# Joint units at a norm: matmuls on x times scale before the root is known, in the mixers' PSUM banks

**Profile.** One profiled execution on the slowest core, in us unless ns is written; L12 is line 12 of the kernel. 1 busy time (PEld: TensorE's weight loads), 2 busy tenths in 40 slices (PEclk: granted clock), 3 DMA queues, 4 the chain that ended last, 5 costly groups with the idle time before them and its releaser, 6 DMA issues.

```text
span 1433.7 us, 20178 instructions
## 1 busy us (share of the span) xinstructions
PE 1349.9 (94%) x7702; PEld 1296.8 (90%) x7702; DVE 1058.4 (74%) x1853; ACT 651.9 (45%) x1031; POOL 155.8 (11%) x179
## 2 busy tenths in 40 slices
PE   5899999999997999999979999999999799999995
PEld 4798788899997999999969988899999799999995
DVE  5789877578756999999966787626877588888332
ACT  4643444544446444542345335454444654454331
POOL 0066000000310000000111800000021100000001
PEclk8999999999998999999989999999999999999998
DMA  9456434322343455557734562332224244444431
GB/s 364 135 203 216 153 127 160 126 89 89 104 129 105 163 163 175 165 180 249 261 133 132 182 229 74 102 105 89 76 94 131 98 157 153 138 156 129 132 122 44
DMA packets 58289, 208.94 MB, mean 146 GB/s; under 512 B 6737, under 2 KB 8913, under 8 KB 56785
## 3 DMA queue, kind: packets, MB, share of 16 engines
q1 hardware_dynamic: 55648, 197.52, 41.4%
q0 software_dynamic: 2544, 10.14, 2.0%
HBM read 203.95 MB, written 3.68 MB: 145 GB/s over the span
## 4 chain that ended last, share of the span: by engine, by line
PE 64%; DVE 22%; issue 6%; ACT 6%; DMA 1%; POOL 1%; SPq 0%; ACTq 0%; DVEq 0%; POOLq 0%
PE acc L787 19%; PE acc L789 18%; PE acc L788 18%; DVE wl L1423 6%; DVE junk_ffn L1477 4%; PE mix L1020 2%; PE mix L998 2%; DVE cv L1549 2%; DVE cv L1551 2%; DVE junk_front L1477 1%; ACT cv L1141 1%; PE mix L925 1%; DVE gates L1588 1%; DMA head<-in_whead_dram 1%; ACT wh L1102 1%
## 5 line engine op out<-in xcount | busy, mean ns | idle before, releaser
L787 PE MATMUL acc<-hh,wh 128*128 128x386 f32 x1600 | 561.7, 351 | 27.1 <-DVE hl L1428 21.2
L789 PE MATMUL acc<-hh,wl 128*128 128x386 f32 x1600 | 549.4, 343 | 0.0
L788 PE MATMUL acc<-hl,wh 128*128 128x386 f32 x1600 | 548.8, 343 | 0.0
L1423 DVE TENSOR_TENSOR wl<-raw,wh 128x1024 fp32r<-128x1024 f32 (+1 forms) x280 | 344.1, 1230 | 160.9 <-ACT wh L1102 158.8
L1102 ACT ACTIVATE wh<-raw 128x1024 fp32r<-128x1024 f32 (+1 forms) x280 | 291.1, 1041 | 149.6 <-PE acc L789 149.6
L787 PEld LDWEIGHTS acc<-hh,wh 128*128 128x128 f32 x1600 | 306.5, 192 | 38.1 <-issue 22.4
L788 PEld LDWEIGHTS acc<-hl,wh 128*128 128x128 f32 x1600 | 308.4, 193 | 2.7
L789 PEld LDWEIGHTS acc<-hh,wl 128*128 128x128 f32 x1600 | 307.1, 192 | 0.0
L787 PE MATMUL acc<-ah,wh 128*128 128x386 f32 x352 | 119.3, 339 | 0.0
L788 PE MATMUL acc<-al,wh 128*128 128x386 f32 x352 | 119.2, 339 | 0.0
L789 PE MATMUL acc<-ah,wl 128*128 128x386 f32 x352 | 119.1, 338 | 0.0
(11 more groups left out here) (233 smaller groups left out, 1591.6 us busy)
## 6 DMA issues: line engine op xcount, KB each, us to landing
raw<-in_wstream_dram SPq DMA_DIRECT2D x248, 512.0 KB, 3.6
rawm<-in_wstream_dram SPq DMA_DIRECT2D x80, 512.0 KB, 3.9
raw<-in_wstream_dram SPq DMA_DIRECT2D x32, 448.0 KB, 3.4
head<-in_whead_dram SPq DMA_DIRECT2D x8, 1024.0 KB, 13.9
crow<-in_cvec_rows_dram POOLq DMA_DIRECT2D x2, 1024.0 KB, 7.2
out_y_dram<-gates POOLq DMA_DIRECT2D x8, 193.0 KB, 2.7
prm<-in_par_dram POOLq DMA_DIRECT2D x2, 591.5 KB, 4.9
x<-in_xs_dram SPq DMA_DIRECT2D x1, 1024.0 KB, 8.3
```

Source lines behind the costliest of these rows:

```text
L787: mm(out, sh, mhi, start=start, stop=False)
L788: mm(out, sh, mlo, start=False, stop=False)
L789: return mm(out, sl, mhi, start=False, stop=stop)
L1423: tt(wl[:, s, 0:n], raw[:, raw_slot(u), 0:n], wh[:, s, 0:n].bitcast(F32), ALU.subtract).then_inc(lo_done, 1)
```

**Starting point.**

| what | value |
|---|---|
| median of three runs | 1437.7 us |
| profiled execution, its own time and its span | 1435.48 us, 1433.7 us |
| busy PE / VectorE / ScalarE / GpSimd | 1349.9 / 1058.4 / 651.9 / 155.8 us |
| VectorE low part of a weight block (L1423) | 280 times, mean 1230 ns |
| VectorE modulation product (L1477, ffn), two for each block | 88 halves, mean 1273 ns |
| VectorE taps of the convolution (L1549, L1551) | 104 each, mean 617 and 619 ns |
| ScalarE bank to cv ahead of the taps (L1199) | 104, mean 663 ns |
| ScalarE table load and silu rows (L1171) behind the norm of layer 0's FFN | 1.28 us, 2 x 1.06 us |
| chain that ended last | PE 64%, DVE 22%, issue 6%, ACT 6% |
| idle PE until DVE hl (L1428) / until POOL sqa (L605) | 21.2 us in 6 / 14.4 us in 4 |
| PE clock in 434-463, 730-760, 1124-1152 us; in 463-730 us | 0.82, 0.77, 0.82; 1.00 |

**Task.**

```python
def rmsnorm(x, g):
    y = x * lax.rsqrt(jnp.mean(x * x, axis=-1, keepdims=True) + EPS)
    return y * g

h  = rmsnorm(x, norm1_g) * (1 + sc1) + sh1      # then h @ w_in: pool, attention and SSD mixers, gates
x  = x + g1 * (merged @ w_out)
h2 = rmsnorm(x, norm2_g) * (1 + sc2) + sh2
up = dwconv_centred(h2 @ ffn_w_up, ffn_conv_w, ffn_conv_b)
x  = x + g2 * ((silu(up_gate) * up_val) @ ffn_w_down)
```

**Modification.** At the last three norm points of the layers (all but the kernel's first) the three joint units no longer take the normed tiles. In the turns of OUT and DOWN ScalarE and VectorE also form the high and low part of x times scale for each tile as soon as it is updated; the two gap columns hold the shifts. The joint units run on these, into the banks mix5, mix6 and mix7, tile group by tile group (STEPS), with the sum of squares as a matmul before the third unit's first tiles. Meanwhile the normed tiles are made as before for the units that follow (tiles 1, 3 and 5 with the scale and the shift in two-operand VectorE instructions), each into hh and hl once the joint step that reads them is done. The weights of units 3, 4 and 5 behind the norm are split at the end of that, before anything is done with the joint banks. Then, in the turn of each joint unit, VectorE multiplies its bank by rs and adds the shift column (rescale), after which ScalarE and the taps go on as before. The last squared tile goes to the ones matmul directly, not by GpSimd. The silu rows of the conditioning vector move from the FFN's norm to UP unit 6. In layer 0, 14 modulation blocks still lie under UP (units 7 to 40, spacing 2.6, before 2 to 41, spacing 3), 18 under DOWN (before 22) and in layer 1 16 under the first mixers' units (before 12).

```diff
 def mod_places():
-    tiles = [(l, m) for l in range(DEPTH) for m in range(MODT)][MOD_HEAD:]
+    scales, shifts = range(KT, 2 * KT), range(KT)
+    tiles = [(0, m) for m in range(MOD_HEAD, MODT)] + [(1, m) for m in (*scales, *shifts, *range(MOD_HEAD, MODT))]
-    units += [(0, UP0 + 3 * i + 2) for i in range(14)] + [(0, DOWN0 + i) for i in range(22)]
-    units += [(1, MIX0 - 12 + i) for i in range(12)] + [(1, UP0 + 5 * i + 4) for i in range(MODT - MOD_G2)]
+    units += [(0, UP0 + 7 + 13 * i // 5) for i in range(14)]
+    units += [(0, u) for u in range(DOWN0, NU - 1) if UNITS[u][2] < 2 or u < DOWN0 + 6]
+    units += [(1, u) for u in FRONT] + [(1, UP0 + 4 * i + 8) for i in range(MODT - MOD_G2)]
...
+STEPS = ((0, 1), (2,), (3,), (4,), (5,), (6, 7))
+EARLY = {0: 6, 1: 3}
+BY_DVE = (1, 3, 5)
...
# TensorE
             def mean_squares(l, i, nth):
                 misc_turn(l, i)
-                pe.wait_ge(sq_sum, KT * nth)
-                mm(mz, ones, sqa[:, :], start=True, stop=True).then_inc(misc_done, 1)
+                pe.wait_ge(sq_sum, (KT - 1) * (nth + 1))
+                mm(mz, ones, sqa[:, :], start=True, stop=False)
+                pe.wait_ge(sq_done, KT * (nth + 2))
+                mm(mz, ones, th[:, (KT - 1) % 2, :], start=False, stop=True).then_inc(misc_done, 1)
...
+            def joint(l, nth):
+                u0 = UP0 if nth else 0
+                banks = (mix5, mix6, mix7)
...
+                pe.wait_ge(scaled_lo, scaled_count(l, nth, EARLY[0]))
+                for n, ks in enumerate(STEPS):
+                    if n == len(STEPS) - 1:
+                        pe.wait_ge(scaled_lo, scaled_count(l, nth, KT - 1))
+                    for i in range(JOINT):
+                        if n == 0:
+                            wait_lo(pe, l * NU + u0 + i)
+                            if i == JOINT - 1:
+                                mean_squares(l, M_N2 if nth else 0, 2 * l + nth - 1)
+                        for k in ks:
+                            last = product(i, k)
...
# ScalarE
+            def norm(l, nth):
+                u0 = UP0 if nth else 0
+                for n, ks in enumerate(STEPS):
+                    for j in ks:
+                        if j in BY_DVE:
+                            act.wait_ge(h_full, count(l, NFULL, (F_N2 if nth else F_N1) + j))
+                            act.wait_ge(joint_step, step_count(l, nth, n))
+                            for v, (a0, a1) in enumerate(SEGS):
+                                last = af(hh[:, j, a0:a1], cv[:, j % 2, a0:a1], ACT.Identity,
+                                          bias=mod[:, (3 * KT if nth else 0) + j, v:v + 1])
+                            last.then_inc(h_hi, 1)
+                        else:
+                            affine(l, nth, j)
+                            if n < len(STEPS) - 1:
+                                act.wait_ge(joint_step, step_count(l, nth, n))
+                                high(l, None, hh[:, j, :], cv[:, j % 2, :])
+                ahead(l, u0)
+                for j in STEPS[-1]:
+                    act.wait_ge(unit_used, count(l, NU, u0 + JOINT - 1))
+                    high(l, None, hh[:, j, :], cv[:, j % 2, :])
+                ahead(l, u0 + 1)
+                ahead(l, u0 + 2)
+            def scaled(l, nth, j):
...
+                for v, (a0, a1) in enumerate(SEGS):
+                    last = af(hh[:, j, a0:a1], x[:, j, a0:a1], ACT.Identity, scale=scale[:, j, v:v + 1])
+                last.then_inc(scaled_hi, 1)
...
             def evac(l, g):
...
+                if joint_group(l, g):
+                    act.wait_ge(rescaled, rescaled_count(l, g))
...
# VectorE
+            def low_scaled(l, nth, j):
...
+                for v, (a0, a1) in enumerate(SEGS):
+                    last = stt(out=hl[:, j, a0:a1], in0=x[:, j, a0:a1], scalar=scale[:, j, v:v + 1],
+                               in1=hh[:, j, a0:a1].bitcast(F32), op0=ALU.mult, op1=ALU.subtract)
+                last.then_inc(scaled_lo, 1)
+            def rescale(l, g):
+                bank = bank_of(l, g)
+                step.then(nc.vector.tensor_copy(wsh[:, :], bank[:, LAT:CTX0]))
+                step.then(tt(bank[:, 0:T], bank[:, 0:T], rs[:, :], ALU.mult))
+                for v, (a0, a1) in enumerate(SEGS):
+                    ts(bank[:, a0:a1], bank[:, a0:a1], wsh[:, v:v + 1], None, ALU.add)
+                nc.vector.memset(bank[:, LAT:CTX0], 0.0).then_inc(rescaled, 1)
...
                 for u in range(NU):
                     if u == UP0:
-                        norm(l, 1, SP_N2)
+                        norm(l, 1)
+                    if u == ROWS_FFN:
                         rows_silu(l + 2, crow, junk_ffn)
...
                         if GROUPS[g][0] in (XBC, UP):
                             group_done(dve, l, g)
+                            if joint_group(l, g):
+                                rescale(l, g)
                             taps(l, g)
...
-                    if u not in (0, UP0) and not last_update:
+                    if not early(l, u) and not last_update:
                         ahead(l, u)
```

More of the change, by code:

```diff
@@ L85 @@
 PREP = DOWN0 + MOD_HEAD + 2
+SCALES_DONE = DOWN0 + 1
+ROWS_FFN = UP0 + 6
+STEPS = ((0, 1), (2,), (3,), (4,), (5,), (6, 7))
+EARLY = {0: 6, 1: 3}
+BY_DVE = (1, 3, 5)
 MIX0 = U_OF[(ZZ, 0, 0)]
@@ L210, in scan_task, with scaled_count, shifted_count, step_count @@
     return y_ if rest == 0 and 0 <= y_ < NY else None
+def scaled_count(l, nth, j):
+    return (2 * l + nth - 1) * (KT + 1) + j + (j >= EARLY[nth]) + 1
+def shifted_count(l, nth):
+    return (2 * l + nth - 1) * (KT + 1) + EARLY[nth] + 1
+def step_count(l, nth, i):
+    return (2 * l + nth - 1) * (len(STEPS) - 1) + i + 1
+def early(l, u):
+    return u in range(UP0, UP0 + JOINT) or u == 0 or l > 0 and u < JOINT
+def joint_group(l, g):
+    kind, j = GROUPS[g]
+    return j < JOINT and (kind == UP or kind == XBC and l > 0)
+def rescaled_count(l, g):
+    kind, j = GROUPS[g]
+    return (2 * l + (kind == UP) - 1) * JOINT + j + 1
 def count(l, per, i):
@@ L439, in build @@
         rs_ready = sem("rs_ready")
+        scaled_hi = sem("scaled_hi")
+        scaled_lo = sem("scaled_lo")
+        shift_ready = sem("shift_ready")
+        joint_step = sem("joint_step")
+        rescaled = sem("rescaled")
         h_full = sem("h_full")
@@ L595, in _, with sum_square @@
             nc.gpsimd.memset(cpad[:, :, :], 0.0).then_inc(zeroed, 1)
-            def sum_square(j, base):
-                pool.wait_ge(sq_done, base + j + 1)
+            def sum_square(j, n):
+                if j == KT - 1:
+                    return
+                pool.wait_ge(sq_done, KT * (n + 1) + j + 1)
                 if j == 0:
@@ L667, in _ @@
                 if l:
-                    group_done(pool, l - 1, G_OF[(OUT, KT - 1)])
+                    pool.wait_ge(mod_used, sum(lu[0] < l for lu in MODS))
                 else:
@@ L800, in open_bank @@
                 def open_bank(g):
-                    if g >= BANKS:
+                    if g >= BANKS and not joint_group(l, g - BANKS):
                         group_read(pe, l, g - BANKS)
+                    elif g >= 2 * BANKS:
+                        group_read(pe, l, g - 2 * BANKS)
+                    elif l and g == JOINT:
+                        group_read(pe, l - 1, NG - 1)
                     return acc[g % BANKS]
@@ L841, in unit @@
                     bank = open_bank(g)
-                    first = SP_MG if (kind, j) == (OUT, 0) else None
+                    first = SP_MG if (kind, j) == (OUT, 0) else SP_N2 if u == UP0 + JOINT else SP_N1 if l and u == JOINT else None
                     srch, srcl = (mh, ml) if kind == OUT else (hh, hl)
@@ L845, in unit @@
                         if first is not None:
-                            pe.wait_ge(h_lo, count(l, NSPLIT, first + k))
+                            pe.wait_ge(h_lo, count(l, NSPLIT, first + (k if kind == OUT else max(k, STEPS[-2][-1]))))
                         w1, w2 = blk(k)
@@ L850, in unit, with first_joint @@
                 last.then_inc(unit_used, 1)
[L852 to L857, removed]
-                for i in range(JOINT):
[L859 to L863, removed]
+            def first_joint():
+                pe.wait_ge(crow_ready, 2)
+                for i in range(JOINT):
+                    wait_lo(pe, i)
                 def product(i, k):
-                    s = (l * NU + u0 + i) % NHL
-                    return three(banks[i][:, 0:T], wh[:, s, P * k:P * k + P], wl[:, s, P * k:P * k + P], hh[:, k, :],
+                    return three(acc[i][:, 0:T], wh[:, i, P * k:P * k + P], wl[:, i, P * k:P * k + P], hh[:, k, :],
                                  hl[:, k, :], k == 0, k == KT - 1)
                 for k in range(KT - 2):
-                    if l == 0 and u0 == 0 and k in (2, 4):
+                    if k in (2, 4):
                         shift_pair(k // 2 + 1)
```

(154 more changed lines are left out.)

20 lines of the change are left out of this document (13 added, 7 removed).

**Outcome.** The edit cost 0.78% of the run time.

The changed kernel takes 1448.6 us (median of four runs, 1446.9 to 1452.2) against 1437.8 us before (1435.9 to 1442.4): 0.8% longer, ratio 1.0078 with a 95% interval of 1.0053 to 1.0104. The profiled executions lie farther apart than the medians, 1449.5 and 1435.5 us, spans 1447.7 and 1433.7.

A forecast was written before the change was run, and what follows sets the result against it. TensorE was taken to bound the kernel, with VectorE becoming the bound right behind the norms. UP +8, DOWN -3.5, layer 1's norms +1 and +3.5, and the end -1 were summed to +8: 1445 us, range 1424 to 1455.

The forecast's parts named there:

- the joint units would start at once and end near 447 us: Layer 0's FFN norm: the 72 joint matmuls fill TensorE's idle time, ending near 447 instead of 456 us.
- unit 3's weights would be split only near 451 us and unit 6's low part come at about 473: Behind layer 0's FFN norm: VectorE's chains of 4.7 to 5.3 us, three times, delay the weights; TensorE idles 9 us.
- The table load of 1.3 us: Behind the norm: a table load of 1.3 us, added to VectorE's three joint-unit chains ahead of unit 6's low part.
- TensorE's clock may fall again: Behind the norm: TensorE's 9 us of idling may lower its clock again, costing 1.7 us.
- in layer 0 VectorE already just kept TensorE's pace under UP: Layer 0's UP stage: silu rows (5 us) and one more modulation block now fall behind unit 6, costing +8 us.
- DOWN would give back 3.5 us by four blocks less: Layer 0's DOWN, VectorE busy 93 of 95 us: loses four blocks, gains eight low parts of 0.75, -3.5 us.
- the mixers' norm of layer 1 would net +1: Layer 1's norm before the mixers: a net cost of +1 us.
- layer 1's FFN norm would cost 3.5 us by the silu rows: Layer 1's norm before UP: +3.5 us, by the silu rows.
- the end would gain 1 us: End of the kernel: -1 us by the direct last square.

**Why the prediction was right, and where its steps missed.**

The time rose to 1448.6 us, 10.8 more than before, where 1445 had been forecast with a range of 1424 to 1455. The main cause is the one named: the rescale of the joint banks and the waits it makes, a serial chain on VectorE ahead of the next weights, gives back more than the early start of the joint units brings. Without the rescale the kernel took 1423.0 us, 25.6 less, and was 1.0% (15 us) faster than before. With only the modulation blocks and silu rows moved it took 1436.9, the same as before. The forecast's sum was +8 us; the stretches of the profiled executions add up to +14.0, the medians lie 10.8 apart.

- **That the joint units would start at once and end near 447 us** held: 434.4 to 448.7 us, where they had ended at 456.6.
- **That unit 3's weights would be split only near 451 us and unit 6's low part come at about 473, as before the change, so that TensorE idles for 9 us** held: VectorE began the two at 451.6 and 472.1, unit 3's first matmul came at 452.9 and unit 6's at 473.3, behind waits of 4.2 and 5.3 us. The parts were an estimated 1.5 us for the rescale (1.55 measured), 0.8 for the evacuation behind it (0.80). The table load of 1.3 us that the sum added was not exposed: VectorE's two taps ran beside it, and the wait for tanh stayed at 0.59 us.
- **That TensorE's clock may fall again, at 1.7 us** held in kind: the granted clock was 0.76, 0.85 and 0.90 of full speed in the windows from 449 to 490 us, 1.00 before and after. Behind each wait some 15 matmuls started 0.32 us apart and not 0.18, about 4.5 us in all (estimate from these starts). The kernel before had two such runs at the same norm, about 3.5 us, so some 1 us was added. The lower of the two levels is 1.2 GHz, the full one 2.4. The Trainium skill, "TensorE: Matmul & The Clock Gate", section "What's actually happening", says that the slow state is the default and activity releases it; in this trace it came back with each of the two waits, and full speed returned while TensorE was at work.
- **That in layer 0 VectorE already just kept TensorE's pace under UP, so that the silu rows and one more modulation block behind unit 6 would cost their full time: +8 us by the end of UP** held for VectorE, whose first update of DOWN came 7.6 us later, but not for TensorE. TensorE ended UP 5.8 us later, counted from the end of OUT, and 2.4 of these were there when it ended unit 6, where the forecast's norm came out near nothing: the early start gave 8.0 us, and the waits and the slow matmuls behind it took some 10.5. Only 3.3 us came behind unit 6. With nothing but the blocks and rows moved TensorE lost 4.2 us there, but it had come to unit 6 2.6 us sooner, since the rows no longer stood ahead of unit 3's weights, and the stretch up to the next norm was as long as before (297.1 us). Nor was keeping pace yet being the bound: with about 28 us of VectorE's work taken out under UP the kernel before took 1436.5 us against 1436.6, no change, while the changed kernel's distance to it fell from 10.8 to 6.0 us, with 5.4 us less in layer 0's stretch.
- **That DOWN would give back 3.5 us by four blocks less** was mis-sized: the last update of DOWN was 6.1 us late, so it gave back 1.4. The first two groups of three weight blocks still hold three modulation blocks each beside the added low parts, and the lateness first grew to 8.5 us. TensorE's own delay stayed at 5.8 to 5.9 us from the first block of DOWN to the last.
- **That the mixers' norm of layer 1 would net +1** missed. The norm itself cost 1.6 us, close enough. What the sum left out is a VectorE-heavy stretch behind it: four more modulation blocks between U and Z, 3.1 us, in the changed kernel and, the same, with only the blocks and rows moved. A further 1.4 us fell in the mixers' stretch, where the granted clock was 0.94 from 870 to 960 us against 0.98 before.
- **That layer 1's FFN norm would cost 3.5 us by the silu rows** came out at 2.9 in sum, near by luck, for the cause was another: with only the blocks and rows moved the stretch was 2.3 us shorter than before, and without the rescale it was 7.2 us shorter than in the changed kernel. The cause is the rescale chain here too.
- **That the end would gain 1 us** by the direct last square held: 1.1.

The order of VectorE's work and its amount are two separate causes. With all of it kept and the weights of unit 6 split behind the second joint unit's taps, the kernel took 1439.9 us, 8.6 less, no faster than before the change; each of layer 1's two norms lost 3 us of its cost, and layer 0 none (303.6 us against 303.0), because there VectorE had no slack to work the delay off.

Not settled: how much of the mixers' 1.4 us belongs to the change. One execution of each was profiled, and this stretch ranged over 283.1 to 286.5 us in the seven kernels that were profiled, with no pattern by what was changed.

**What to carry to other kernels.**

Starting TensorE's work before a factor is known saves its wait only if the factor's later use is not itself ahead of TensorE's next operand on the engine that prepares it: sum that engine's queue from the norm to the next weights, in order, before counting the saved wait. Put the next operand's preparation before the repair work, and first make sure that the engine has slack in the stage behind; where it has none, order moves the wait and does not shorten it.

**What the runs showed of the hardware that was not expected.**

The busy share did not tell whether VectorE was the bound. From 490 to 635 us it was busy 132.4 us before and 132.5 us after the change, 91% both times; taking the same 28 us of work out changed nothing in the first kernel (1436.6 to 1436.5 us) and brought the second nearer to the first by about 5 us (from 10.8 to 6.0). What told them apart was TensorE's count of matmuls in the window, 819 against 798. With only the blocks and rows moved it was 796, again with VectorE busy for 132.2 us, though that kernel's whole time had not changed. The Trainium skill, "Perfetto Trace Analysis", section "Identifying the Most-Contended Engine", calls occupancy a fair measure of how close VectorE is to its limit and matmul busy time a poor one for TensorE; the second half agrees with this case (143.2 us busy of 145 with 21 matmuls missing), and for the first the measurement decides: equal occupancy, different bound.

The ten executions of the kernel with the moved places alone ran from 1433.0 us at a mean granted clock of 0.979 to 1440.9 us at 0.969. The same instructions differ by 8 us, as much as several steps of this study, so a stretch is compared by its own start and end and not by one total.
